# Two sets of raw inputs in the second attention, and its heads written out

### Which function is being tuned?

```python
def mla_attention(c_q, c_kv, k_rope, positions, g_q, g_kv, w_uq, w_ukv):
    ...                                   # q_nope, q_rope, k_nope, v per head; k_r shared
    scale = (MLA_NOPE + MLA_ROPE) ** -0.5
    def one_block(qs):
        qn, qr = qs
        sc = (jnp.einsum('bqhd,bkhd->bhqk', qn, k_nope)
              + jnp.einsum('bqhr,bkr->bhqk', qr, k_r))
        p = jax.nn.softmax(sc.astype(jnp.float32) * scale, axis=-1).astype(v.dtype)
        return jnp.einsum('bhqk,bkhe->bqhe', p, v)
    o = _from_blocks(lax.map(one_block, (_to_blocks(q_nope), _to_blocks(q_rope))))
    return o.reshape(b, s, MLA_HEADS * MLA_V)

x = x + merged @ w_out
x = x + moe_ffn(rms_norm(x, g_ffn), ...)  # 32 experts, top 4
```

### What does the change do?

The second attention gets a second set of raw inputs. Even heads use `q_raw2`, `k_raw2`, `r_raw2` and `v_raw2` (head 0 still borrows the q, k and v raws of the first attention, and now `r_raw2`), odd heads use the old set. Each set has its own arrival semaphores. The loads of q, k and r of head h wait for the splits of head h-2, and those of v likewise. The loop over heads, in all engines and in SyncE's queue, is written out.

```diff
--- before.py
+++ after.py
@@ -240,6 +240,10 @@
     k_raw = at("k_raw", 73, [P, SEQ])
     v_raw = at("v_raw", 75, [P, NT, P])
     r_raw = at("r_raw", 197, [P, SEQ])
+    q_raw2 = at("q_raw2", 199, [P, SEQ])
+    k_raw2 = at("k_raw2", 201, [P, SEQ])
+    v_raw2 = at("v_raw2", 171, [P, NT, P])
+    r_raw2 = at("r_raw2", 149, [P, SEQ])
     qs = [[at(f"q{s}{i}", 79 + 4 * i + 2 * (s == "lo"), [P, SEQ], F32R) for s in ("hi", "lo")] for i in range(2)]
     ks = [[at(f"k{s}{i}", 87 + 4 * i + 2 * (s == "lo"), [P, SEQ], F32R) for s in ("hi", "lo")] for i in range(2)]
     vs = [[at(f"v{s}{i}", 95 + 4 * i + 2 * (s == "lo"), [P, NT, P], F32R) for s in ("hi", "lo")] for i in range(2)]
@@ -570,19 +574,18 @@
         class Kind:
             pass
 
-        v_seen = sem("v_seen")
-
         def attention_kind(name, units, score_tiles, loads, dmas):
 
             k = Kind()
             k.name, k.units, k.loads, k.dmas = name, units, loads, dmas
             k.items = NT // units
             k.turn_banks = 1 if name == "da" else 2
-            k.raws = [daq_raw, dak_raw] if name == "da" else [q_raw, k_raw, r_raw]
+            k.raws = [[daq_raw, dak_raw]] * 2 if name == "da" else [[q_raw2, k_raw2, r_raw2], [q_raw, k_raw, r_raw]]
             k.parts = [daq, dak] if name == "da" else [qs, ks, rs]
-            k.v_raw, k.vs = (dav_raw, dav) if name == "da" else (v_raw, vs)
-            k.qk_in = sem(f"{name}_qk_in")
-            k.v_in = sem(f"{name}_v_in")
+            k.v_raw, k.vs = ([dav_raw] * 2, dav) if name == "da" else ([v_raw2, v_raw], vs)
+            k.sets = 1 if name == "da" else 2
+            k.qk_in = [sem(f"{name}_qk_in{i}") for i in range(k.sets)]
+            k.v_in = [sem(f"{name}_v_in{i}") for i in range(k.sets)]
             k.hi = sem(f"{name}_hi")
             k.lo = sem(f"{name}_lo")
             k.v_hi = sem(f"{name}_v_hi")
@@ -616,13 +619,8 @@
         def heads_loop(eng, one_head):
 
 
-            for p in range(2):
-                one_head(p, p, p == 0)
-            with eng.Fori(1, HEADS // 2 - 1) as i:
-                for p in range(2):
-                    one_head(2 * i + p, p, False)
-            for p in range(2):
-                one_head(HEADS - 2 + p, p, False)
+            for h in range(HEADS):
+                one_head(h, h % 2, h == 0)
 
         def sp_attention(sp, kd):
 
@@ -631,7 +629,7 @@
             def qk_of(h):
                 if kd is da:
                     return [(daq_raw[:], qkT_d[bass.ds(h * P, P), :]), (dak_raw[:], qkT_d[bass.ds(h * P + QK_W, P), :])]
-                q, k, _ = raws(ml, h)
+                q, k, r_raw = raws(ml, h)
                 return [(q[:], qnT_d[bass.ds(h * P, P), :]), (k[:], knT_d[bass.ds(h * P, P), :]),
                         (r_raw[0:ROPE, :], qrT_d[bass.ds(h * ROPE, ROPE), :]),
                         (r_raw[ROPE:P, :], qrT_d[bass.ds(h * ROPE, ROPE), :])]
@@ -639,12 +637,12 @@
             values = (va_d if kd is da else vb_d).rearrange("(t p) (h c) -> h p t c", p=P, c=P)
             def first_head():
                 for dst, src in qk_of(0):
-                    sp.dma_start(dst, src).then_inc(kd.qk_in, 16)
+                    sp.dma_start(dst, src).then_inc(kd.qk_in[0], 16)
                 if kd is da:
                     sp.wait_ge(chunk_used, GCH)
                 else:
                     sp.wait_ge(da.v_lo, HEADS)
-                sp.dma_start(v_rows(kd, 0)[:], values[0]).then_inc(kd.v_in, 16)
+                sp.dma_start(v_rows(kd, 0)[:], values[0]).then_inc(kd.v_in[0], 16)
 
             if kd is da:
                 sp.wait_ge(c_lo, NCT + 1)
@@ -655,9 +653,9 @@
                     sp.wait_ge(da.hi, da.loads * h)
                     sp.wait_ge(da.lo, da.loads * h)
                     for dst, src in qk_of(h):
-                        sp.dma_start(dst, src).then_inc(da.qk_in, 16)
+                        sp.dma_start(dst, src).then_inc(da.qk_in[0], 16)
                     sp.wait_ge(da.v_lo, h)
-                    sp.dma_start(dav_raw[:], values[h]).then_inc(da.v_in, 16)
+                    sp.dma_start(dav_raw[:], values[h]).then_inc(da.v_in[0], 16)
                     sp_chunk(sp, GCH + RAW + h - 1)
                 sp_chunk(sp, GCH + RAW + HEADS - 1)
                 return
@@ -667,29 +665,27 @@
             sp.wait_ge(da.lo, da.loads * HEADS)
             first_head()
             sp.wait_ge(chunk_used, PCH)
-            with sp.Fori(1, HEADS) as h:
-                pairs, v = qk_of(h), values[bass.ds(h, 1)].rearrange("h p t c -> p (h t) c")
-                split_ = sp.snap(kd.loads * h)
-                sp.wait_ge(kd.hi, split_)
-                sp.wait_ge(kd.lo, split_)
-                for dst, src in pairs:
-                    sp.dma_start(dst, src).then_inc(kd.qk_in, 16)
-                sp.wait_ge(kd.v_lo, h)
-                nc.sync.sem_inc(v_seen, 1)
-                sp.dma_start(v_raw[:], v).then_inc(kd.v_in, 16)
-            sp.wait_ge(v_seen, HEADS - 1)
+            for h in range(1, HEADS):
+                if h > 1:
+                    sp.wait_ge(ml.hi, ml.loads * (h - 1))
+                    sp.wait_ge(ml.lo, ml.loads * (h - 1))
+                for dst, src in qk_of(h):
+                    sp.dma_start(dst, src).then_inc(ml.qk_in[h % 2], 16)
+                if h > 2:
+                    sp.wait_ge(ml.v_lo, h - 1)
+                sp.dma_start(v_rows(ml, h)[:], values[h]).then_inc(ml.v_in[h % 2], 16)
 
         def lent(kd, h):
             return kd is ml and isinstance(h, int) and h == 0
 
         def raws(kd, h):
-            return [daq_raw, dak_raw, r_raw] if lent(kd, h) else kd.raws
+            return [daq_raw, dak_raw, r_raw2] if lent(kd, h) else kd.raws[h % 2]
 
         def parts(kd, h, p):
             return [daq[0], dak[0], rs[0]] if lent(kd, h) else [b[p] for b in kd.parts]
 
         def v_rows(kd, h):
-            return dav_raw if lent(kd, h) else kd.v_raw
+            return dav_raw if lent(kd, h) else kd.v_raw[h % 2]
 
         def v_part(kd, h, p):
             return dav[0] if lent(kd, h) else kd.vs[p]
@@ -697,7 +693,7 @@
         def act_qk(act, kd, h, p, scored, count):
 
 
-            act.wait_ge(kd.qk_in, 16 * kd.dmas * (h + 1))
+            act.wait_ge(kd.qk_in[h % kd.sets], 16 * kd.dmas * (h // kd.sets + 1))
             if scored is not None:
                 act.wait_ge(scored, count)
             for r, (hi, _) in zip(raws(kd, h), parts(kd, h, p)):
@@ -705,7 +701,7 @@
 
         def act_v(act, kd, h, p):
 
-            act.wait_ge(kd.v_in, 16 * (h + 1))
+            act.wait_ge(kd.v_in[h % kd.sets], 16 * (h // kd.sets + 1))
             if not early(h):
                 act.wait_ge(kd.summed, 2 * (h - 1))
             elif kd is ml:
```

### Where does the old version spend its time?

How to read it: one execution, slowest core, us unless ns; L and a number is a source line. 1 busy time by engine, 2 the same in 40 slices (tenths; PEclk the granted TensorE clock), 3 DMA queues, 4 the chain that set the end, 5 groups by cost and what they waited for, 6 DMA issues and landing times.

```text
span 1923.5 us, 25677 instructions
## 1 busy us (share of the span) xinstructions
PE 1842.5 (96%) x8887; PEld 1518.8 (79%) x8887; DVE 1417.1 (74%) x1079; ACT 1207.5 (63%) x1076; POOL 276.9 (14%) x274
## 2 busy tenths in 40 slices
PE   7999999999778997999999999999999999999995
PEld 6888876777667886788888888888888888888884
DVE  4322332766446346999999999999999999999995
ACT  4333333777676123577778777777777777777773
POOL 0000001222432011521111111110110011101100
PEclk9999999999899998999999999999999999999998
DMA  5343455333224353899999999999999999999993
GB/s 195 101 148 120 119 176 171 126 104 132 72 66 156 132 181 124 312 390 395 385 398 389 387 391 383 395 384 381 387 376 388 379 380 390 384 378 386 374 381 110
DMA packets 188582, 530.21 MB, mean 276 GB/s; under 512 B 21945, under 2 KB 54244, under 8 KB 188534
## 3 DMA queue, kind: packets, MB, share of 16 engines
q1 hardware_dynamic: 172848, 485.09, 66.7%
q0 software_dynamic: 14928, 44.42, 8.2%
q10 hardware_dynamic: 758, 0.04, 0.0%
HBM read 495.84 MB, written 42.11 MB: 280 GB/s over the span
## 4 chain that ended last, share of the span: by engine, by line
PE 87%; issue 3%; DVE 3%; DMA 2%; ACT 2%; POOL 2%; SPq 0%; POOLq 0%; ACTq 0%; DVEq 0%
PE ps L2078 35%; PE ps L2081 17%; PE ps L552 4%; PE ps L550 4%; PE ps L551 4%; PE ps L557 2%; PE ps L559 2%; PE ps L558 2%; PE ps L873 2%; PE ps L2056 2%; PE ps L874 1%; PE ps L875 1%; PE ps L2064 1%; PE ps L782 1%; PE ps L810 1%
## 5 line engine op out<-in xcount | busy, mean ns | idle before, releaser
L1745 DVE TENSOR_TENSOR wlo<-raw,whi 128x2048 fp32r<-128x2048 f32 x128 | 292.7, 2288 | 24.2 <-ACT whi L1577 23.5
L1745 DVE TENSOR_TENSOR mwlo<-mraw,mwhi 128x2048 fp32r<-128x2048 f32 x128 | 290.2, 2287 | 21.0 <-ACT mwhi L1577 19.7
L1745 DVE TENSOR_TENSOR mwlo<-raw,mwhi 128x2048 fp32r<-128x2048 f32 x128 | 287.3, 2285 | 2.2
L1577 ACT ACTIVATE mwhi<-mraw 128x2048 fp32r<-128x2048 f32 x128 | 242.6, 1912 | 63.3 <-DMA mraw<-in_w_down 27.5
L1577 ACT ACTIVATE whi<-raw 128x2048 fp32r<-128x2048 f32 x128 | 245.4, 1918 | 49.8 <-DMA raw<-in_w_down 23.4
L472 DVE TENSOR_TENSOR wlo<-raw,whi 128x2048 fp32r<-128x2048 f32 (+2 forms) x46 | 100.5, 2187 | 208.2 <-ACT whi L466 207.7
L1577 ACT ACTIVATE mwhi<-raw 128x2048 fp32r<-128x2048 f32 x128 | 242.1, 1913 | 13.8 <-PE ps L2081 7.0
L2078 PE MATMUL ps<-mwhi,xT_hi 128*128 128x512 f32 x760 | 238.6, 395 | 0.0
L2081 PE MATMUL ps<-mwhi,xT_lo 128*128 128x512 f32 x760 | 235.0, 390 | 0.0
L2078 PE MATMUL ps<-mwlo,xT_hi 128*128 128x512 f32 x760 | 234.9, 390 | 0.0
L466 ACT ACTIVATE whi<-raw 128x2048 fp32r<-128x2048 f32 (+2 forms) x46 | 84.3, 1835 | 177.8 <-PE ps L552 108.7
(11 more groups left out here) (349 smaller groups left out, 3761.6 us busy)
## 6 DMA issues: line engine op xcount, KB each, us to landing
raw<-in_w_up SPq DMA_DIRECT2D x126, 1024.0 KB, 9.2
raw<-in_w_gate SPq DMA_DIRECT2D x66, 1024.0 KB, 10.7
mraw<-in_w_down SPq DMA_DIRECT2D x64, 1024.0 KB, 9.2
raw<-in_w_down SPq DMA_DIRECT2D x64, 1024.0 KB, 11.1
mraw<-in_w_gate SPq DMA_DIRECT2D x62, 1024.0 KB, 11.0
raw<-in_w_in SPq DMA_DIRECT2D x24, 1024.0 KB, 5.3
raw<-in_w_uq SPq DMA_DIRECT2D x18, 256.0 KB, 4.6
qkT_scratch<-ostage POOLq DMA_DIRECT2D x4, 1024.0 KB, 8.1
```

What stands on the lines that cost most here:

```text
L1577: nc.scalar.activation(mwhi[slot_of(g, c, MSPL)][:], mraw[slot_of(g, c, MRAW)][:], ACT.Copy).then_inc(m_hi_done, 1)
L1745: nc.vector.tensor_tensor(mwlo[s][:], mraw[r][:], mwhi[s][:].bitcast(F32), ALU.subtract).then_inc(m_lo_done, 1)
```

### How long did it take before?

| | before |
|---|---|
| median of 3 runs | 1928.61 us (1928.48 to 1932.34) |
| profiled execution, its time | 1926.05 us |
| its span | 1923.5 us |
| mean granted TensorE clock | 0.982 |
| TensorE busy | 96% |
| ScalarE busy | 63% |
| VectorE busy | 74% |
| GpSimd busy | 14% |
| heads 1 to 6 of the second attention, 508 to 591 us | about 13 to 14.5 us a head |

### What was predicted before the run?

The prediction took a cycle through all engines, not one engine, to bound the kernel where the change acts. 1928.6 - 4.3 (load wait) - 4 (clock) = 1920.3 us; it forecast 1920.5 us, range 1914 to 1926 us.

### Faster or slower?

| | before | after |
|---|---|---|
| median, 8 runs each | 1928.97 us (1927.82 to 1932.66) | 1924.12 us (1917.47 to 1924.84) |
| profiled execution, its span | 1923.5 us | 1922.3 us (its time 1924.41 us) |

The account below looks back on a forecast made before the run.

Parts of the forecast that it names:

- the loads were exposed: Second attention, heads 2 to 7: ScalarE waits four times for the rotary part, issued only behind the previous head's v load; 4.3 us.
- this wait counts in full: ScalarE and GpSimd stand in the chain of the second attention, so the whole 4.3 us of waiting is saved.
- the clock gives about 4 us more: TensorE before a head's scores: shorter idle keeps full clock in perhaps half of five heads, 5 x 0.5 x 1.7 us.
- The 1.7 us: TensorE's work lost at half clock over 4 us after the idle stretch before a head's scores.
- The ceiling of 8.5 us: Clock gain on TensorE if all five heads stay at full clock: 8.5 us.
- the two terms add: Second attention: the 4.3 us of load wait and about 4 us of clock are both subtracted from 1928.6 us.
- the clock would stay full in perhaps half the heads: TensorE's idle stretch shrinks by about 1 us a head, so full clock holds in perhaps half of five heads.
- writing out the loop costs or saves a few tenths: In each engine, writing out the loop over heads changes the time by a few tenths of a us.
- The feared cost of fetching more code: Rival: instruction fetches stall engines about 1 us a head while the clock drops as before; ends about 1930 us, no faster.
- two raw sets are what brings the loads forward: Second attention: with two raw sets each load is issued about a head earlier and the 4.3 us wait goes.
- head 1's load gains nothing: Head 1 of the second attention: its load still waits for the gates to end, so no gain.
- the later stages keep their length: Stages after the second attention start earlier and take as long as before.

### Why was the prediction right, and which term of it was mis-sized?

The main cause: in the second attention the loads of q, k and the rotary part of the next head stood in SyncE's queue behind the load of v, and that behind a wait for the split of the v before. This closed a ring of load, split and next load of 13.1 to 14.3 us a head in four of the five heads from head 2 to head 7, longer than the 11.6 to 12.8 us that the engines need. With the loads out of the ring the five heads take 59.7 us instead of 68.1 us, 8.4 us less. The order of the loads alone does it: with the heads written out and nothing else changed the kernel took 1930.6 us, and with q, k and r moved ahead of v besides, still with one set of raw inputs, 1922.5 us, where the kernel before took 1931.8 us (ratio 0.9946, 0.9929 to 0.9963; the change itself had 0.9953, 0.9942 to 0.9964).

The ring can be added up from one head of the kernel before. The split of v ends at 550.56 us. The v load is issued 0.23 us later. From there to the end of the issue of r it is 3.1 us (550.79 to 553.89), to its use at 557.75 us 3.9 us. ScalarE then goes through three splits, two maps, two exps and two scales, 5.1 us, before it splits the next v (562.83 us), and GpSimd has that one's low part 2.0 us later, at 564.82 us: 14.26 us in all. In the last head the rotary part was in use 2.7 us after its issue (581.58 to 584.24 us), and the ring took 13.1 us.

The five heads one by one, in us, each from GpSimd's low part of q to the next one's:

| heads | before | of that ScalarE's wait for r | clock in the scores before | after | clock in the scores after |
|---|---|---|---|---|---|
| 2 to 3 | 13.44 | 0 | half | 13.37 | half |
| 3 to 4 | 13.94 | 2.03 | full | 11.58 | full |
| 4 to 5 | 14.26 | 1.45 | half | 11.59 | full |
| 5 to 6 | 13.43 | 0.59 | half | 11.58 | full |
| 6 to 7 | 13.06 | 0.26 | half | 11.58 | full |
| sum | 68.13 | 4.33 | | 59.70 | |

- That the loads were exposed, being issued only behind v: right. Of ScalarE's 4.3 us of waits nothing is left.
- That this wait counts in full: right. Without its wait each of the last three heads before takes 12.8 us, and 12.8 us is what a head at half clock took where the loads were early (the changed kernel with loops put back into its engines). Together the five come to 63.8 us without their waits.
- That the clock gives about 4 us more, as 5 heads x 0.5 x 1.7 us: the sum came out, with 63.8 - 59.7 = 4.1 us left beside the wait, but this is the term that was mis-sized, twice. Three heads came from half clock to full, where 2.5 were counted, and they won 1.2 us each, not 1.7 us: 3.7 us. The other 0.4 us lies in the two heads whose clock did not change. The 1.7 us is what TensorE loses, not what the head loses; with the changed kernel's loops put back a head at half clock took 12.8 us where its like at full clock took 11.8 us, so of the 1.2 us some 0.2 us may be the loops'. Only the first head lost 1.6 us by it (13.4 us here, 11.8 us at full clock with the loads reordered). That two wrong factors gave the right 4 us is luck. The ceiling of 8.5 us for five heads was too high as well, since one of the five was at full clock before.
- That the two terms add holds only in this order, the load first. With TensorE kept busy by added matmuls, and so at full clock in most heads, but the loads as before, the wait for the load grew from 4.3 to 6.2 us, three heads at full clock took 14.2, 14.3 and 13.1 us, and the kernel gained nothing (ratio 0.9995, 0.9986 to 1.0005). The visible wait was small in most heads because half clock had stretched the engines' own work from 11.9 to 12.8 us a head: at full clock, in head 3 to head 4 before, it was 2.0 us. A kernel with early loads and the clock held low in every head was not tried; that side rests on the single heads named.
- That the clock would stay full in perhaps half the heads: it stayed full in four of five, where before it was one of five. TensorE's wait for the low part of r ahead of the scores of heads 3 to 6 was 1.2 to 1.7 us, from 1.4 to 4.0 us before, and the clock stayed at 1.00 behind it.
- That writing out the loop costs or saves a few tenths: right. Written out alone the kernel kept its time (ratio 0.9993, 0.9982 to 1.0004), and with loops put back into the engines of the changed kernel the gain stayed (0.9946). The feared cost of fetching more code did not show. In single heads at full clock writing out may have won 0.2 us: less their waits they took 11.9 us before and 11.7 us written out.
- That two raw sets are what brings the loads forward: they do, but they are not needed. One set serves as well once q, k and r go ahead of v.
- That head 1's load gains nothing: right, 16.7 us from head 1 to head 2 before, 17.0 us after.
- That the later stages keep their length: not in the profiled execution, where the end is only 1.2 us earlier though the output projection begins 5.3 us earlier. The same instructions met a lower clock there, 0.65 instead of 0.72 from 736 to 770 us and 0.93 instead of 1.00 from 1870 to 1895 us. The changed kernel's runs show the same: the three at a mean clock of 0.982 to 0.983 took 1917.5 to 1920.2 us, the five at 0.981 took 1924.0 to 1924.8 us. The median measured, 1924.1 us, is 3.6 us above the predicted 1920.5 us, inside its range of 1914 to 1926 us. Why the clock differs between executions of the same instructions was not tried.

The Trainium skill, in DMA: Bandwidth & Descriptors, section Anatomy of one DMA — SWDGE (gpsimd) path, says, beside its account of DMAs issued from GpSimd, that a DMA engine does not wait for semaphores: the wait is done by the issuing sequencer ahead of the dispatch. By that rule a wait ahead of one load holds back every load behind it in the same queue, and the traces, where SyncE issues, agree: before the change q was issued at 551.77 us, though the low parts it waits for were done at 547.92 us, because the v load stood ahead of it until 550.79 us.

The Trainium skill's TensorE: Matmul & The Clock Gate, section HAM oscillation, tells of a kernel whose DMA waits let the clock fall so that each tile starts slow. The trace of the kernel before agrees that half clock followed its longest idle stretches (3.98 us, 2.75 us), and the run with added matmuls adds that keeping the clock up did not pay while the load was still late (1931.8 us, as before).

### What carries over to other kernels?

When two waits meet in one cycle, read each ring by itself: add up the load's ring (free buffer, issue, landing, split) and the compute ring at full clock; the longer one is the period, and the wait that the profile shows is only their difference. Before a second buffer is spent, look at what the load stands behind in its queue: the order of the loads gave the whole gain here with no added memory. A fall of the clock may be a symptom of the late load; here it paid back only once the load was early.

### What did the runs show of the hardware beyond that?

- The length of the idle stretch alone does not tell whether the clock falls. With the loops put back into the changed kernel it fell behind 1.87 us of waiting (547.73 us) and stayed full behind 1.82 us (572.28 us); with the added matmuls it stayed full behind 2.13 us (549.19 us) and fell behind 2.44 us (563.46 us).
- GpSimd's first low part of the second attention, with the same work ahead of it, began between 484.6 and 489.2 us in the six profiled executions of six kernels, and in the changed kernel's trace the clock from 14 to 24 us was 0.83 where it was 1.00 before. A gain of half a per cent is therefore read from the stage's own period and from several runs, not from two spans.
